# One table of places for all weight loads of a hybrid decoder trunk: two places for the stream, four query chunks kept

## The diff under test

The place of each load is worked out before the kernel is built, in one table for all units. The stream has 2 places (chunks 0 to 13), and chunks 14 to 17 are kept for a layer. In a layer's first unit the 4 kept places are also open to the stream until their kept chunk comes; each load takes the place whose last use is furthest back. The first unit's kept chunks are loaded in turn after the stream, the rest of x after all of the first unit's chunks, and at the change of layer the first two chunks are requested before the wait for the parameters' places. The semaphore of the kept chunks is gone; each place has one.

```diff
-WSLOTS = 3
-KEPT = 3
+WSLOTS = 2
+KEPT = 4
 STREAMED = NW - KEPT
-WMAX = KC * max(WIDTHS)
+WMAX = KC * max(WIDTHS[:STREAMED])
+KMAX = KC * WIDTHS[-1]
+PLACES = WSLOTS + KEPT
+
+
+def weight_loads():
+
+    loads, last_use, filled = {}, {}, [0] * PLACES
+    for u in range(UNITS):
+        first = u % BLOCKS == 0
+        for c in range(NW):
+            if c >= STREAMED and not first:
+                loads[u, c] = loads[u - 1, c]
+                last_use[loads[u, c][0]] = u * NW + c + 1
+                continue
+            if c >= STREAMED:
+                at = WSLOTS + c - STREAMED
+            else:
+                free = [p for p in range(PLACES if first else WSLOTS) if p < WSLOTS or WIDTHS[c] * KC <= KMAX]
+                at = min(free, key=lambda p: last_use.get(p, 0))
+            filled[at] += 1
+            loads[u, c] = (at, filled[at], last_use.get(at, 0))
+            last_use[at] = u * NW + c + 1
+    return loads
+
+
+LOADS = weight_loads()
...
-        def wchunk(c):
-
-            if c >= STREAMED:
-                n = KC * WIDTHS[c]
-                return kept[:, (c - STREAMED) * n:(c - STREAMED + 1) * n].rearrange("p (k n) -> p k n", k=KC)
-            s = c % WSLOTS
-            return wr[:, s * WMAX:s * WMAX + KC * WIDTHS[c]].rearrange("p (k n) -> p k n", k=KC)
-
+        def place(u, c):
+
+            at, n = LOADS[u, c][0], KC * WIDTHS[c]
+            if at >= WSLOTS:
+                return kept[:, (at - WSLOTS) * KMAX:(at - WSLOTS) * KMAX + n]
+            return wr[:, at * WMAX:at * WMAX + n]
+
+        def wchunk(u, c):
+
+            return place(u, c).rearrange("p (k n) -> p k n", k=KC)
...
-            def load_kept(layer):
-                n = KC * WIDTHS[-1]
-                for i in range(KEPT):
-                    sp.dma_start(kept[:, i * n:(i + 1) * n], chunk_source(layer, STREAMED + i)).then_inc(kept_in, 16)
-
-            def load_weights(u, first=0, end=STREAMED):
+            def load_weights(u, first=0, end=NW):
                 for c in range(first, end):
-
-                    if c >= WSLOTS:
-                        sp.wait_ge(chunk_done, nth(u, NW, c + 1 - WSLOTS))
+                    if c >= STREAMED and u % BLOCKS != 0:
+                        continue
+                    at, _, used = LOADS[u, c]
+                    if used > 0:
+                        sp.wait_ge(chunk_done, used)
                         sp.sem_inc(sp_hold, 1)
-                    elif u > 0:
-                        last = max(range(c, STREAMED, WSLOTS))
-                        sp.wait_ge(chunk_done, nth(u - 1, NW, last + 1))
-                        sp.sem_inc(sp_hold, 1)
-                    n = KC * WIDTHS[c]
-                    s = c % WSLOTS
-                    sp.dma_start(wr[:, s * WMAX:s * WMAX + n], chunk_source(u // BLOCKS, c)).then_inc(w_in[s], 16)
+                    sp.dma_start(place(u, c), chunk_source(u // BLOCKS, c)).then_inc(w_in[at], 16)
 
             load_cols(0)
-            load_weights(0, 0, WSLOTS)
+            load_weights(0, 0, 3)
             sp.wait_ge(tables, 2)
             load_params(0)
-            load_weights(0, WSLOTS, 2 * WSLOTS)
+            load_weights(0, 3)
             sp.dma_start(xv[:, 1:, :], x_src[:, 1:, :]).then_inc(x_rest_in, 16)
-            load_kept(0)
-            load_weights(0, 2 * WSLOTS)
-            for layer in range(DEPTH):
-                if layer:
-                    u = layer * BLOCKS
+            for u in range(1, UNITS):
+                if u % BLOCKS == 0:
+                    load_weights(u, 0, WSLOTS)
                     sp.wait_ge(xn_ready, u * 2)
                     sp.wait_ge(sc_ps, u * len(ROUTED))
-                    load_cols(layer)
-                    load_params(layer)
-                    load_weights(u, 0, WSLOTS)
-                    sp.wait_ge(chunk_done, u * NW)
-                    load_kept(layer)
+                    load_cols(u // BLOCKS)
+                    load_params(u // BLOCKS)
                     load_weights(u, WSLOTS)
-                for u in range(layer * BLOCKS + 1, (layer + 1) * BLOCKS):
+                else:
                     load_weights(u)
...
             def wait_w(u, c):
-                if c >= STREAMED:
-                    pe.wait_ge(kept_in, nth(u // BLOCKS, 16 * KEPT, 16 * KEPT))
-                    return
-                s = c % WSLOTS
-                per = len(range(s, STREAMED, WSLOTS))
-                pe.wait_ge(w_in[s], nth(u, 16 * per, 16 * (c // WSLOTS + 1)))
-
-            def tokens_by(c, n0, n1, dst):
-                w = wchunk(c)
+                at, n, _ = LOADS[u, c]
+                pe.wait_ge(w_in[at], 16 * n)
```

More of the change, by code:

```diff
@@ L173, in build @@
         wr = sb("wr", [P, WSLOTS * WMAX])
-        kept = sb("kept", [P, KEPT * KC * WIDTHS[-1]])
+        kept = sb("kept", [P, KEPT * KMAX])
         prow = sb("prow", [P, ROW_W])
@@ L321, in build @@
         pcol_in = sem("pcol_in")
-        kept_in = sem("kept_in")
         ident_clear = sem("ident_clear")
@@ L330, in build @@
         params_in = sem("params_in")
-        w_in = [sem(f"w_in{s}") for s in range(WSLOTS)]
+        w_in = [sem(f"w_in{s}") for s in range(PLACES)]
         chunk_done = sem("chunk_done")
@@ L800, in wait_w, with tokens_by @@
             def wait_w(u, c):
-                if c >= STREAMED:
-                    pe.wait_ge(kept_in, nth(u // BLOCKS, 16 * KEPT, 16 * KEPT))
-                    return
-                s = c % WSLOTS
-                per = len(range(s, STREAMED, WSLOTS))
-                pe.wait_ge(w_in[s], nth(u, 16 * per, 16 * (c // WSLOTS + 1)))
-            def tokens_by(c, n0, n1, dst):
-                w = wchunk(c)
+                at, n, _ = LOADS[u, c]
+                pe.wait_ge(w_in[at], 16 * n)
+            def tokens_by(u, c, n0, n1, dst):
+                w = wchunk(u, c)
                 for k in range(KC):
@@ L812, in tokens_by, with channels_by @@
                 return last
-            def channels_by(c, b, a, blocks=2):
-                w = wchunk(c)
+            def channels_by(u, c, b, a, blocks=2):
+                w = wchunk(u, c)
                 for i in range(blocks):
@@ L831, in in_A @@
                     wait_w(u, c)
-                    tokens_by(c, 0, WIDTHS[c], bank(2, at, at + WIDTHS[c])).then_inc(chunk_done, 1)
+                    tokens_by(u, c, 0, WIDTHS[c], bank(2, at, at + WIDTHS[c])).then_inc(chunk_done, 1)
             def in_Q(u):
@@ L837, in in_Q @@
                 wait_w(u, AFTER_A)
-                channels_by(AFTER_A, 3, 0).then_inc(chunk_done, 1)
+                channels_by(u, AFTER_A, 3, 0).then_inc(chunk_done, 1)
             def in_B(u, n):
@@ L842, in in_B @@
                 wait_w(u, c)
-                last = tokens_by(c, 0, 256, bank(4, n * 256, (n + 1) * 256))
+                last = tokens_by(u, c, 0, 256, bank(4, n * 256, (n + 1) * 256))
                 if n == 1:
                     pe.wait_ge(cbuf_ready, nth(u, 1, 1))
-                    last = tokens_by(c, 256, 256 + 2 * HEADS, bank(3, 256, 256 + 2 * HEADS))
+                    last = tokens_by(u, c, 256, 256 + 2 * HEADS, bank(3, 256, 256 + 2 * HEADS))
                 last.then_inc(chunk_done, 1)
@@ L853, in in_C @@
                 wait_w(u, c)
-                tokens_by(c, 0, 256, bank(0, n * 256, (n + 1) * 256)).then_inc(chunk_done, 1)
+                tokens_by(u, c, 0, 256, bank(0, n * 256, (n + 1) * 256)).then_inc(chunk_done, 1)
             def in_D(u, n):
                 wait_w(u, n)
-                channels_by(n, 0, n * 256).then_inc(chunk_done, 1)
+                channels_by(u, n, 0, n * 256).then_inc(chunk_done, 1)
             def latents(u):
@@ L994, in w_out @@
                 pe.wait_ge(mixT_ready, nth(u, 4, max(3, n + 1)))
-                w = wchunk(AFTER_C + n).rearrange("p k n -> p (k n)").rearrange("p (k n) -> p k n", k=2)
+                w = wchunk(u, AFTER_C + n).rearrange("p k n -> p (k n)").rearrange("p (k n) -> p k n", k=2)
                 k0 = BRANCH_ROWS[n] // P
@@ L1012, in queries @@
                 wait_w(u, AFTER_OUT + n)
-                channels_by(AFTER_OUT + n, n // 2, n % 2 * 256).then_inc(chunk_done, 1)
+                channels_by(u, AFTER_OUT + n, n // 2, n % 2 * 256).then_inc(chunk_done, 1)
             def key_scores(u, g):
```

## The computation

```python
hn = rmsnorm(x, norm1_g[l])
proj = hn @ w_in[l]
...
mix = jnp.concatenate([out_a, out_b, out_c, out_d], axis=-1)
x = x + mix @ w_out[l]
x = x + peer_ffn(rmsnorm(x, norm2_g[l]), p_w_q[l], p_sub_keys[l], p_u[l], p_v[l])
...
# in peer_ffn, for each block of 128 tokens, eb and gb 128 x 128
a = jnp.einsum('tkd,td->tk', u_emb[eb], xb)
act = jax.nn.gelu(a) * gb
return jnp.einsum('tk,tkd->td', act, v_emb[eb])
```

## The kernel as it stood

| | us |
|---|---|
| time, median of 3 runs (3027.95 to 3034.53) | 3032.56 |
| time of the profiled execution | 3022.59 |
| its span | 3020.9 |
| PE busy | 2632.2 |
| DVE busy | 2226.8 |
| POOL busy | 1277.0 |
| ACT busy | 1249.2 |

### One profiled run, no edit

How to read it: one execution, slowest core, us unless ns; L and a number is a source line. 1 busy time by engine, 2 the same in 40 slices (tenths; PEclk the granted TensorE clock), 3 DMA queues, 4 the chain that set the end, 5 groups by cost and what they waited for, 6 DMA issues and landing times.

```text
span 3020.9 us, 31299 instructions
## 1 busy us (share of the span) xinstructions
PE 2632.2 (87%) x8720; PEld 1373.6 (45%) x8720; DVE 2226.8 (74%) x5964; ACT 1249.2 (41%) x3783; POOL 1277.0 (42%) x1069
## 2 busy tenths in 40 slices
PE   6689898998988988799898889889988898978787
PEld 6455453553545534355354444445444453533232
DVE  6588867878677876678767886688867878666664
ACT  3135434353443533335344443435434354334333
POOL 1134345344443444334344344543345343456565
PEclk9799999999999999899999999999999999999999
DMA  7399999999999999999999999999999999999998
GB/s 270 113 421 412 403 418 421 414 410 399 421 419 418 395 390 418 418 413 411 405 420 420 408 406 411 421 416 406 411 412 421 411 398 387 420 411 422 421 395 370
DMA packets 169407, 1206.65 MB, mean 399 GB/s; under 512 B 20496, under 2 KB 20496, under 8 KB 24592
## 3 DMA queue, kind: packets, MB, share of 16 engines
q0 software_dynamic: 147456, 1073.81, 86.4%
q1 hardware_dynamic: 21776, 130.85, 10.7%
HBM read 1202.49 MB, written 2.10 MB: 399 GB/s over the span
## 4 chain that ended last, share of the span: by engine, by line
PE 33%; DMA 23%; DVE 22%; issue 10%; POOL 8%; ACT 3%; SPq 0%; POOLq 0%; DVEq 0%; ACTq 0%
DMA ring<-uv,eidx 23%; PE acc L1037 22%; POOL ring L565 8%; DVE ring L1537 8%; PE ps L819 5%; PE ps L811 2%; DVE mix L1365 1%; DVE routing L1446 1%; PE ps L999 1%; DVE routing L1439 1%; ACT diag L770 1%; DVE routing L1453 1%; PE ps L901 1%; ACT acts L764 1%; DMA wr<-w_all 1%
## 5 line engine op out<-in xcount | busy, mean ns | idle before, releaser
L1037 PE MATMUL acc<-ring,diag 128*128 128x512 f32 x4096 | 1956.7, 628 | 309.1 <-ACT diag L770 308.1
L565 POOL DMA_INDIRECT ring<-uv,eidx x1024 | 1269.1, 1239 | 1721.6 <-PE acc L1037 1233.8
L1537 DVE CUSTOM_DVE_ANT_0 ring<-xn,ring 128x1024 f32<-128x1024 f32 x1024 | 1223.9, 1223 | 624.5 <-DMA ring<-uv,eidx 611.8
L1037 PEld LDWEIGHTS acc<-ring,diag 128*128 128x128 f32 x4096 | 786.2, 200 | 1383.1 <-issue 827.9
L762 ACT ACTIVATE gel<-dots 128x1 f32<-128x1 f32 x1024 | 206.6, 202 | 1205.0 <-DVE dots L1537 1202.9
L770 ACT ACTIVATE diag<-ident,acts 128x128 f32<-128x128 f32 x1024 | 411.1, 401 | 62.9 <-PE acc L1037 30.1
L764 ACT ACTIVATE acts<-gel,gates 128x1 f32<-128x1 f32 x1024 | 301.7, 295 | 33.4
L811 PE MATMUL ps<-wr,xT 128*128 128x256 f32 (+3 forms) x1024 | 179.2, 329 | 7.1 <-DMA wr<-w_all 7.1
L811 PEld LDWEIGHTS ps<-wr,xT 128*128 128x128 f32 x1024 | 161.7, 192 | 40.5 <-issue 20.1
L1365 DVE SCALAR_TENSOR_TENSOR mix<-glu,pcol,mix 128x128 f32<-128x128 f32 x480 | 147.3, 348 | 7.4
L819 PEld LDWEIGHTS ps<-xT,wr 128*128 128x128 f32 x1024 | 121.6, 197 | 15.5 <-issue 12.5
(11 more groups left out here) (272 smaller groups left out, 1446.4 us busy)
## 6 DMA issues: line engine op xcount, KB each, us to landing
wr<-w_all SPq DMA_DIRECT2D x88, 1024.0 KB, 9.2
ring<-uv,eidx POOLq DMA_INDIRECT x1024, 12.8
wr<-w_all SPq DMA_DIRECT2D x8, 1056.0 KB, 12.3
wr<-w_all SPq DMA_DIRECT2D x16, 512.0 KB, 7.9
kept<-w_all SPq DMA_DIRECT2D x6, 1024.0 KB, 28.5
wr<-w_all SPq DMA_DIRECT2D x8, 640.0 KB, 6.9
pmat<-mats SPq DMA_DIRECT2D x2, 1408.0 KB, 16.5
prow<-rows SPq DMA_DIRECT2D x2, 1252.0 KB, 12.8
```

Source lines behind the costliest of these rows:

```text
L565: nc.gpsimd.indirect_dma_start(out=ring[:, s * 2 * D:(s + 1) * 2 * D], out_offset=None, in_=uv[:, :], in_offset=bass.IndirectOffsetOnAxis( ...
L1037: last = T.matmul(acc[:, n * 512:(n + 1) * 512], diag[:, d * P:(d + 1) * P], ring[:, a:a + 512], start=False, stop=False, skip_group_check ...
L1537: V_.tensor_tensor_reduce(out=u_row, in0=xn(u)[:, :], in1=u_row, scale=1.0, scalar=0.0, op0=ALU.mult, op1=ALU.add, accum_out=dots[:, s:s + ...
```

## Expected

It took the transfer engines to bound the kernel from the first gathers on. Its terms, 12.7 + 5 - 1 = 17 us, brought 3032.6 to about 3015 us, range 3003 to 3026.

## On the chip

Faster: a run takes 0.65% less time than it did.

The changed kernel took 3008.82 us (median of 4 runs, 3007.38 to 3013.07), the kernel before 3030.26 us on the same chip (4 runs, 3026.68 to 3034.53). The ratio is 0.9935, 95% interval 0.9917 to 0.9953: between 14 and 25 us faster, 21.4 us by the medians. The profiled execution's span went from 3020.9 to 3005.6 us, 15.3 us less: the profiled execution of the kernel before (3022.59 us) was faster than all four of its timed runs, so the profiles show less of the gain than the medians do.

The account below looks back on a forecast made before the run.

Parts of the forecast that it names:

- one load costs 2.54 us at 413 GB/s, and after one of six moves into the full stretch 12.7 us stay: Full stretch: six loads fewer save 15.2 us; one load, no longer fetched while engines idle, moves in, leaving 12.7 us.
- 5 us of the 9.4 us that PE waited for weights in the first unit: First unit, before gathers: PE's weight waits of 7.1 and 2.3 us shrink, and 5 us of gain reaches the end.
- two places bring a few waits of 1 to 3 us per unit; take 1 us off: Weight stream: later chunk requests cause short waits, tightest at out2's chunk; the ring absorbs most, costing 1 us.
- the change of layer counts as nothing: Change of layer: first two chunks come before the parameters, but transfer engines are full there, so no gain counted.
- The way to the other side: Seven units: late weights stop PE, transfer engines run dry; 35 us loss against 17 gain, about 3050 us; slower: 0.07.

## Afterwards

### Why the prediction was right, and where its terms were off

The kernel took 3008.8 us, 21 us less than before, where 3015 and a gain of 17 to 18 us had been forecast. The main cause is bytes: past the first gather the transfer engines are busy for a share of 1.00, and six weight loads of 1 MB fewer take less time there. Loading 24 chunks more in the changed kernel made it 51 us slower, 2.1 us each (1.8 to 2.4), and nearly all of it, 49.8 us, shows as VectorE's longer wait for gathered rows. So the six, less half a load that moved into the full part, are worth about 11.5 us. A kernel with the new order but three places, three kept chunks and all 126 loads measures the same part directly: it was 13 us (8 to 18) slower than the changed kernel. The second cause is the first unit of the first layer, in which the stream now uses all six places and the rest of x and the kept chunks no longer stand ahead of chunk 6: the first expert product starts at 144.5 in place of 148.8 us. Together 16 us, inside the measured 14 to 25; the remaining 5 us of the median are not explained, and are no larger than what repeats of one kernel differ by (3007.4 to 3013.1 us).

- Step "one load costs 2.54 us at 413 GB/s, and after one of six moves into the full stretch 12.7 us stay": held in size. The measured price was 2.1 us (1.8 to 2.4), a little under the byte price. Reloading only chunk 14, which restores the six loads, cost 8 us with an uncertainty of 6. By that alone the step would be undecided; the kernel with 24 added loads settled it. The subtraction was twice too large: the load that no longer runs in the idle part is chunk 2, which has 512 KB, and the part ahead of the first product moved 0.5 MB less (27.5 against 28.0 MB). By the forecast's own price 13.9 us would stay, by the measured one 11.5. That the sum came out near is in part luck: this error and the price that was a little too high pull in opposite directions.
- Step "5 us of the 9.4 us that PE waited for weights in the first unit": held, 4.3 us in the first profile and 4.9 in the second. PE's waits for weights there are gone, and PE waits 2.92 us for VectorE at a new place and 2.2 us more at three others, which is why half comes through. Three places and three kept chunks with the new order alone gained 7 us (4 to 10), 4.4 of them here.
- Step "two places bring a few waits of 1 to 3 us per unit; take 1 us off": the allowance was right to be small, but its wait was mis-sized and its place was wrong. PE's waits for weights are 3.0 us in the whole run, four waits of 0.16 to 1.20 us, and none in the output projection, which had been named as the tightest. They all stand at chunk 4, the third of A. In the timeline of PE after, chunk 2 is done at 181.9, and chunk 4 is wanted at 190.5, 8.7 us later; half of the 640 KB loads of this kernel take 8.8 us or more:

```profile
...
179.92 1.95 PE L820 MATMUL ps<-wr,xT 128*128 128x128 f32 x16
...
188.57 1.95 PE L820 MATMUL ps<-wr,xT 128*128 128x128 f32 x16
191.36 2.44 PE L820 MATMUL ps<-wr,xT 128*128 128x160 f32 x16 [0.84 <-DMA wr<-w_all]
...
```

With the same 126 loads, two places took 3014.3 us and three 3019.1 us, so the shorter lead costs nothing that shows; the 1 us that was taken off for it is below what these runs resolve.
- Step "the change of layer counts as nothing": held within what is resolved. The stretch that holds it fell from 381.5 to 372.8 us and looked like the main gain, but the next one rose from 358.5 to 361.5, and with the order undone there alone the kernel took 3009.4 us, the changed kernel's time to within 6 us.
- What the forecast did not see is how the two parts hang together. It priced two places by ordinary units alone. With two places, four kept chunks and the order of before in both first units, the kernel took 3025.6 us, ratio 0.9999 (0.9990 to 1.0008): the bytes saved past the first gather were paid back ahead of it, where the first expert product started at 159.9 us, 11 us later than in the kernel before. With the new order in the first layer alone it was 3009.4 us. The 4.3 us gained over the kernel before hide a 15 to 16 us difference between a first unit with two places and the order of before and one with six places and the new order; how much of it is the places and how much the order was not separated.
- The way to the other side, a ring that runs dry for want of weights and 3050 us, did not occur: 1 MB loads landed in 9.3 us at the median (9.2 before), and PE waited 3.0 us for weights in the whole run, 0.1% of it.

Whether the price of 2.1 us in place of 2.54 has a cause of its own stays open: its interval ends just below the byte price, and the rate of a full stretch differs from one profile to the next by up to 2% (409 to 417 GB/s).

### What to carry to other kernels

Where the transfer engines are full, give space to what is loaded again and again rather than to a longer lead, and price it at bytes over the measured rate (2.54 us here, 2.1 measured). Then look at the part of the run in which nothing else is in flight: there the same places are worth latency, and a buffer whose later content is not due yet can serve the stream. When a single stretch seems to hold the gain, add it to its neighbour before believing it, and when a small count of transfers gives a difference as small as the noise, multiply the count.

### What the runs showed of the hardware

With the run divided where VectorE finishes each block, the profiles show a share of the transfer engines of 0.99 to 1.01 in the ordinary stretches (the first, second and fourth to sixth of eight), but the rate under it is not one figure: 409 to 414 GB/s in two profiles of the changed kernel, 414 to 417 with chunk 14 loaded again, in an execution that was the fastest of its five. What sets it was not found.

The Trainium skill, in "DMA: Bandwidth & Descriptors", section "Specifications", gives 435 GB/s as the ceiling of the fabric and about 358 GB/s as the limit of HBM for one core. On this single core the transfers, nearly all of them reads from HBM, ran at 409 to 415 GB/s in those stretches of some 360 us in the kernels before and after. That is above the second figure, which therefore did not bind here, and below the first; whether the first is what binds, no run here shows.

A load of weights of 1 MB lands in 9.3 us at the median while gathers of the ring, a MB each, take 12.5 us, although both share the full engines. In the same page of the Trainium skill, section "Queues, rings and completion order", the engines are said to take turns between the queue rows for which they have work; by that rule a load that stands nearly alone in its queue passes gathers that queue behind one another, and the two landings agree with it, though no run here tells it apart from another cause.
